# Squares, scales and scans of a streaming-encoder kernel issued earlier, a subtraction cut in eight, projections redistributed

## The chip, the cores and the metric

The kernel runs as one program on the 8 cores of one Trainium2 chip. Every core computes its own 512 of the 4096 positions, but carries the recurrent state from the first position on, so the cores differ in data alone. The metric is the device time of the slowest core in microseconds; a run's number is one execution, and runs of one kernel are compared by their median.

## The reference

One layer (depth 1) over x of 4096 x 1024, all in float32:

```
h  = rmsnorm(x, pre_g);  p = h @ w_in                     # 1024 -> 3712 columns
ps = p + (previous position's p - p) * mu                 # token shift, the first 2176 columns
r, k, v, z_r = four times 512 columns; wd, ad = 64 columns each
decay = exp(-exp(-softplus(-(w0 + tanh(wd) @ w_up)) - 0.5));  a = sigmoid(a0 + ad @ a_up)
kk = k * k_k normalised per head;  k = k * (1 + (a - 1) * k_a)
for each position, 8 heads of 64 x 64:
    state = state * decay - (state @ kk) (kk * a) + v k;   y = state @ r
y_rwkv = (group_norm(y) + bonus(r, k, r_k) * v) * silu(z_r)
y_conv = silu(layer_norm(depthwise_conv31(u * sigmoid(g)))) * silu(z_c)
out = x + rmsnorm([y_rwkv, y_conv] @ w_out, post_g)
```

## The kernel before

**Phases.** `own_phase` projects the core's own positions; `state_phase` runs the recurrence over all 4096 positions; `y_phase` and the output phase finish the core's 512. The change lies in `state_phase` alone. It cuts the positions into 32 tiles of 128 (two chunks of 64) and works in slots s = -4 to 32. In slot s three tiles are in hand: e = s + 1 (rates, decays, normalised keys), i = s (the triangular inverse that replaces the step-by-step rule inside a chunk) and c = s - 1 (the state carried over its two chunks). Below, "odd" and "even" are the parity of s.

**Engines and order.** Each engine has one program, written out in its block, and works strictly in order: `slot(s)` of the scalar, gpsimd, vector and tensor blocks. Semaphores tie them. Names of steps: "lora_w" and "lora_a" (low-rank products for decay and rate), "L", "ak0", "ak1" (products of A with B and K), "y0", "y1" (what a chunk reads from the state), "bkT0", "bkT1" (four transposes of BK each), "x00" to "x11", "kk" (sums of squares of keys), "q2" to "q16" and "u2" to "u16" (four levels of the inverse: `level_q`, `level_u`; `turn` transposes U on VectorE between them), "s0", "s1" (state products), "vT" (transposes of v), "q32", "d32" (`off_q`, `off_d`) and "rs".

**Ring.** Every step takes the next of six PSUM banks in the order of `slot_steps` (L638 and after). TensorE may fill a step's bank only when the step six places before it is drained, and `before_fill` waits for that.

**Projections.** A block m is 256 positions; its input xT is split into a rounded part (`xhi`, ScalarE, L967) and a remainder (`xlo`, POOL, `low`, L1038), and nine units of 128 columns are projected with three products per 128 rows: 24 matmuls a unit (L1351). Even slots issue five units (120 matmuls), odd ones four (96). They are filler on TensorE: `fill(point)` issues them up to the share that FILL_SHARES gives each of 12 points, here a twelfth each. At the same points, `hook(point)` on the other engines handles units that are complete: VectorE scales by the row norm (`raw_unit`, L1150), ScalarE multiplies twice (`keep_unit`, L871 and L872), POOL mixes neighbouring positions (`mix_unit`, L1032 to L1034). Two PSUM banks hold the projections, so a unit waits for the scaling of the unit two before.

**Row norms.** `square(m, j)` on ScalarE (L864) squares half of x in place and accumulates its sum, in an odd slot at hooks 3 and 5. `scales(m)` on VectorE makes the reciprocal root by an integer guess and three Newton steps on 128 x 2 numbers, each piece waiting for the one before (L1157, L152, L155, L159, L162, L165), and two diagonal matrices (L1162). It is a generator; `tick()` runs its next piece, and after `level_d` what is left. TensorE multiplies the diagonals by ones (step "rs", L1560, last of an odd slot), and ScalarE copies the result to `rsb` (L1000). The block's x arrives by a DMA that the sync engine issues when POOL's subtraction is done; the next xT when the squares are.

**The start of a slot.** ScalarE: tanh of lora_w (L894) and lora_a (L898), copy of y0 (L902), a square (L905), two more passes for the rates (L907, L910), copies of A (L919) and of bkT0 and bkT1 (L926). POOL: k0 (L1057), the decay logs (L1061), k_mod and the product of rate and key (L1065, L1067). VectorE: masks of L and ak (L1185 to L1202), then four scans of the decay logs (L1209), then `take_x(0)` (L1216), "kk" (L1241, L1243), the level-2 mask, `take_state(0)` (L1227, L1232). TensorE's state product "s0" reads what `take_x(0)` writes, "y1" what `take_state(0)` writes; "q16" waits for `level_u(8)` (L1257).

Of the kernel before, what the change touches and what calls it, by code (L numbers as in the profile page):

```python
# [19 lines left out]
KB = D // P  # L20
# [612 lines left out]
FILL_SHARES = (10, 10, 10, 10, 10, 10, 10, 10, 10, 10, 10, 10)  # L633
# [3 lines left out]
def slot_steps(s, tiles):  # L637
# [5 lines left out]
             ("s1", c and s < tiles), ("u8", i), ("q16", i), ("vT", i), ("u16", i), ("q32", i), ("d32", i),  # L643
             ("rs", s % 2 and 0 <= (s + 3) // 2 < tiles // 2)]
# [3 lines left out]
def state_phase(nc, shapes, inp, kept, first):  # L648
    cst, load_shapes = shapes
    tag, tiles = "b", SEQ // TT  # L650
    with ExitStack() as ctx:
# [202 lines left out]
        def _(act):  # L854
            ch = Chain(act, ech)
            act.wait_ge(g_loaded, 16)
            def square(m, j):

                if j == 0:
                    act.wait_ge(n_loaded, 16 * (m + 1))  # L860
                    if m >= 1:

                        act.wait_ge(rs_ready, 2 * m)
                act.activation(xn[:, j], xn[:, j], ACT.Square, accum_out=ss[:, 0, j:j + 1]).then_inc(ss_ready, 1)  # L864
# [14 lines left out]
            def slot(s):  # L879
# [77 lines left out]
                squared = s % 2 and 0 <= (s + 3) // 2 < blocks  # L957
                if squared:
                    square((s + 3) // 2, 0)
# [9 lines left out]
                if squared:  # L969
                    square((s + 3) // 2, 1)  # L970
# [3 lines left out]
                if has_i:  # L974
# [5 lines left out]
                    ring.drained(last, ("vT", s))  # L980
                hook(9)
# [15 lines left out]
                if ("rs", s) in ring.at:  # L997
                    m = (s + 3) // 2
                    ring.wait_filled(act, ("rs", s))
                    ring.drained(act.activation(rsb[:, m % 2], ring[("rs", s)][:, 0:RB], ACT.Copy), ("rs", s))  # L1000
# [6 lines left out]
            act.wait_ge(setup, 2)  # L1007
            for s in slots[1:]:
                slot(s)
# [3 lines left out]
        def _(pool):  # L1013
# [22 lines left out]
            def low(m):  # L1036
                pool.wait_ge(hi_ready, m + 1)
                pool.tensor_tensor(xlo[:, m % 2], xt[:], xhi[:, m % 2].bitcast(F32), SUB).then_inc(lo_ready, 1)  # L1038

            def slot(s):  # L1040
# [22 lines left out]
                if has_e:  # L1063
                    pool.wait_ge(t1_ready, e + 1)
# [53 lines left out]
        def _(v):  # L1118
# [45 lines left out]
            def slot(s):  # L1164
# [41 lines left out]
                if has_e:  # L1206
                    v.wait_ge(aff_ready, e + 1)
                    for p in range(NP):
                        last = v.tensor_tensor_scan(cum[:, p], cst("run"), cum[:, p], 0.0, MUL, ADD)  # L1209
                    last.then_inc(cum_ready, 1)  # L1210
# [23 lines left out]

                hook(1)
                if has_c:
                    take_x(0)
                if has_e:
# [5 lines left out]
                hook(2)  # L1244

# [735 lines left out]
```

## Time and profile before

| | |
|---|---|
| median of 3 runs | 1636.8 us (1625.04, 1636.8, 1637.04) |
| the profiled execution's own time | 1631.53 us |
| its span, slowest core (core 1) | 1629.7 us |
| spans of the other cores | 1601.9 to 1619.9 us |
| TensorE busy in matmuls | 1352.0 us, 83% |
| VectorE, ScalarE, POOL busy | 957.3, 752.7, 610.2 us |
| slots of the state phase | 33 to 42 us each, slot 11 from 706.2, slot 12 from 743.0, slot 13 from 777.8 us |

All rows below are of core 1. Times are from the span's start. The granted clock is the share of TensorE's full speed: 1.00 is 2.4 GHz, 0.50 is 1.2 GHz, and a value between is a mean over a stretch that has both. A wait is idle time of the engine just before an instruction, put down to the instruction that ended it. Matmuls are pipelined, so a group's printed end can lie after the next one's start.

### The profile page before, as it was taken

Reading aid. Unit: us, or ns where it says so; the run is one execution under the profiler, and the core shown is the slowest. Engines: PE = TensorE matmul, PEld = TensorE weight load, DVE = VectorE, ACT = ScalarE, POOL = GpSimd, SP = SyncE. Lnnn points to the kernel's source line nnn. Section 1 sums busy time; section 2 is a strip of 40 time slices with the busy share of each in tenths; the row PEclk is TensorE's granted clock in tenths of the full one; section 3 lists DMA queues with packets and bytes.
Section 4 is the critical chain, followed back from the end, with each engine's and each line's share of the span. In section 5 each row is a group of like instructions: output and inputs, shape, how many; then the busy total and the mean of one; then the engine's idle time right before and its main releaser. Section 6 shows DMA issues by size and latency. Waiting matters only on the chain. (4 is left out here: it accounts for less than half of the span.)

```text
span 1629.7 us, 69069 instructions; the slowest of 8 cores (1601.9 to 1629.7 us)
## 1 busy us (share of the span) xinstructions
PE 1352.0 (83%) x31034; PEld 1217.5 (75%) x31034; DVE 957.3 (59%) x1981; ACT 752.7 (46%) x1718; POOL 610.2 (37%) x801
## 2 busy tenths in 40 slices
PE   4787655999898989888998999889998999865958
PEld 3677545888788878778888888788888888754736
DVE  1799934455556656556555666556656655543172
ACT  3232234655455645445554555445556654411151
POOL 1465603544343535434343435344443533301040
PEclk8888766889798989989897999789999988755669
DMA  7311414110000001010000000000100111218311
GB/s 142 104 53 46 149 46 135 43 55 30 29 29 30 29 29 32 27 54 30 29 29 29 29 29 30 29 29 29 55 30 29 43 35 46 87 39 261 132 65 52
DMA packets 59814, 90.71 MB, mean 56 GB/s; under 512 B 34144, under 2 KB 37216, under 8 KB 57472
## 3 DMA queue, kind: packets, MB, share of 16 engines
q1 hardware_dynamic: 59520, 86.28, 17.2%
q8 instruction: 246, 4.03, 1.0%
q14 instruction: 48, 0.39, 0.1%
HBM read 72.62 MB, written 13.65 MB: 53 GB/s over the span
## 5 line engine op out<-in xcount | busy, mean ns | idle before, releaser
L1351 PE MATMUL b_pj<-b_x_hi,b_w_hi 128*128 128x256 f32 x1152 | 353.8, 307 | 35.0 <-DVE b_w_lo L1124 34.0
L1351 PE MATMUL b_pj<-b_x_lo,b_w_hi 128*128 128x256 f32 x1152 | 352.3, 306 | 0.0
L1351 PE MATMUL b_pj<-b_x_hi,b_w_lo 128*128 128x256 f32 x1152 | 351.9, 305 | 0.0
L1351 PEld LDWEIGHTS b_pj<-b_x_hi,b_w_hi 128*128 128x128 f32 x1152 | 234.0, 203 | 42.7 <-issue 26.5
L1351 PEld LDWEIGHTS b_pj<-b_x_lo,b_w_hi 128*128 128x128 f32 x1152 | 233.9, 203 | 5.0
L1351 PEld LDWEIGHTS b_pj<-b_x_hi,b_w_lo 128*128 128x128 f32 x1152 | 232.9, 202 | 5.3
L871 ACT ACTIVATE b_keep<-b_raw,b_mu 128x256 f32<-128x256 f32 x144 | 73.2, 508 | 302.2 <-DVE b_raw L1150 301.0
L1032 POOL COPY b_carry<-b_raw 128x1 f32<-128x1 f32 x144 | 29.9, 208 | 390.2 <-ACT b_raw L872 389.9
L593 PE MATMUL a_pj<-a_x_hi,a_w_hi 128*128 128x272 f32 x320 | 103.9, 325 | 48.1 <-DVE a_raw L547 28.1
L1150 DVE TENSOR_TENSOR b_raw<-b_pj,b_rs 128x256 f32<-128x256 f32 x144 | 60.1, 418 | 123.0 <-PE b_pj L1351 120.9
L1387 PE MATMUL b_bank<-b_U,b_L_T 32*32 32x16 f32 x8192 | 100.5, 184 | 31.9 <-DVE b_U L1257 21.5
L1387 PEld LDWEIGHTS b_bank<-b_U,b_L_T 32*32 32x32 f32 x8192 | 86.9, 111 | 51.9 <-DVE b_U L1257 27.1
L593 PEld LDWEIGHTS a_pj<-a_x_hi,a_w_hi 128*128 128x128 f32 x320 | 70.3, 220 | 51.5 <-issue 51.5
L1209 DVE TENSOR_TENSOR_SCAN b_log_W<-shape_consts_state,b_log_W 128x128 f32<-128x128 f32 x128 | 103.8, 870 | 4.7 <-POOL b_log_W L1061 3.7
L593 PE MATMUL a_pj<-a_x_hi,a_w_lo 128*128 128x272 f32 x320 | 101.3, 316 | 0.0
L593 PE MATMUL a_pj<-a_x_lo,a_w_hi 128*128 128x272 f32 x320 | 101.2, 316 | 0.0
L1232 DVE TENSOR_TENSOR b_X_V<-b_S_sum,b_W_end 64x256 f32<-64x256 f32 x126 | 92.6, 735 | 3.0
L1257 DVE TENSOR_TENSOR b_U<-b_U,b_bank 128x128 f32<-128x128 f32 x128 | 36.5, 285 | 95.5 <-PE b_bank L1402 95.3
L1033 POOL TENSOR_TENSOR b_mix<-b_raw,b_keep 128x255 f32<-128x255 f32 x144 | 91.5, 635 | 0.0
L1249 DVE TENSOR_TENSOR b_Q<-b_bank,shape_consts_state 128x128 f32<-128x128 f32 x128 | 36.7, 287 | 87.6 <-PE b_bank L1387 85.6
L1065 POOL TENSOR_TENSOR b_k_mod<-b_k_mod,b_mix 128x512 f32<-128x512 f32 x32 | 42.7, 1334 | 118.1 <-ACT b_k_mod L910 118.1
L1402 PE MATMUL b_bank<-b_Q,b_U_T 32*32 32x16 f32 x6144 | 78.7, 185 | 9.2 <-issue 8.8
(213 smaller groups left out, 3214.8 us busy)
## 6 DMA issues: line engine op xcount, KB each, us to landing
b_xT<-in_xT_seen SPq DMA_DIRECT2D x16, 1024.0 KB, 5.1
b_xT<-in_x_seen SPq DMA_DIRECT2D x16, 1024.0 KB, 5.1
a_w<-in_w_units SPq DMA_DIRECT2D x20, 512.0 KB, 3.6
out_w<-in_w_out SPq DMA_DIRECT2D x8, 512.0 KB, 14.8
b_mix<-in_w_prefix SPq DMA_DIRECT2D x5, 576.0 KB, 10.1
a_xT<-in_xT_own SPq DMA_DIRECT2D x4, 544.0 KB, 9.7
a_x<-in_x_own SPq DMA_DIRECT2D x1, 2048.0 KB, 15.0
own_mix<-a_mix SPq DMA_DIRECT2D x8, 256.0 KB, 2.6
```

Source lines behind the costliest of these rows:

```text
L593: last = pe.matmul(pj[b][h][:], w[:, st, kb], x[:, kb, hs], start=kb == 0 and n == 0, stop=kb == KB - 1 and n == 2)
L871: act.activation(keep[:, g % 2], raw[:, g % 2], ACT.Copy, scale=mq[:, o:o + 1])
L1033: pool.tensor_tensor(out[:, 1:], past[:, b, 0:RB - 1], keep[:, b, 1:], ADD)
L1065: pool.tensor_tensor(km[:], km[:], mixed_units(U_K, e, NP), MUL).then_inc(km_ready, 1)
L1150: v.tensor_tensor(raw[:, g % 2], pj[g % 2][:], rsb[:, m % 2], MUL).then_inc(raw_ready, 1)
L1209: last = v.tensor_tensor_scan(cum[:, p], cst("run"), cum[:, p], 0.0, MUL, ADD)
L1232: last = v.tensor_tensor(every_second(nxt, par), T[half(par)], bc(WE[half(par), c % 3, :, ck], HD), MUL)
L1249: ring.drained(v.tensor_tensor(Q[:], ring.blocks((f"q{b}", s), QB // 2), over(cst(f"level{b}"), NH), MUL), (f"q{b}", s))
L1257: ring.drained(v.tensor_tensor(cols, cols, u, ADD), (f"u{b}", s))
L1351: last = pe.matmul(pj[g % 2][:], w[:, kb, cs], x[:, m % 2, kb], start=kb == 0 and n == 0, stop=kb == KB - 1 and n == 2)
L1387: last = pe.matmul(out[rows, j], LD[rows, j], cols[rows, j], start=True, stop=True)
L1402: last = pe.matmul(out[rows, j], ut[rows, j], Q[rows, j], start=True, stop=True)
```

## The change

Five edits, all in `state_phase`. The shares of projections become 0, 20, 0, 20 and eight times 10: none between "y0" and "bkT0" nor between "kk" and "q2", double behind "bkT1" and "s0". Step "rs" moves ahead of level 16's second half ("u16"), on TensorE, on ScalarE and in the ring. Both squares of a block are issued at the end of the even slot before, behind hook 11 (the first block's before slot -3). On VectorE one scan comes before `take_x(0)` and three after it; the ticks start behind the scans, and the rest of `scales` is run before `level_u(8)`. POOL waits for `cum_ready` before k_mod, and its subtraction is eight instructions of 256 columns, one per row block.

```diff
-FILL_SHARES = (10, 10, 10, 10, 10, 10, 10, 10, 10, 10, 10, 10)
+FILL_SHARES = (0, 20, 0, 20, 10, 10, 10, 10, 10, 10, 10, 10)
...
-             ("s1", c and s < tiles), ("u8", i), ("q16", i), ("vT", i), ("u16", i), ("q32", i), ("d32", i),
-             ("rs", s % 2 and 0 <= (s + 3) // 2 < tiles // 2)]
+             ("s1", c and s < tiles), ("u8", i), ("q16", i), ("vT", i), ("rs", s % 2 and 0 <= (s + 3) // 2 < tiles // 2),
+             ("u16", i), ("q32", i), ("d32", i)]
... ScalarE: `square(m, j)` at hooks 3 and 5 of odd slots goes; `rsb` is copied ahead of hook 9
+            def squares(m):
+                act.wait_ge(n_loaded, 16 * (m + 1))
+                if m >= 1:
+                    act.wait_ge(rs_ready, 2 * m)
+                for j in range(2):
+                    act.activation(xn[:, j], xn[:, j], ACT.Square, accum_out=ss[:, 0, j:j + 1]).then_inc(ss_ready, 1)
                 hook(11)
+                if s % 2 == 0 and s > first_slot and 0 <= m < blocks:
+                    squares(m)
... POOL
-                pool.tensor_tensor(xlo[:, m % 2], xt[:], xhi[:, m % 2].bitcast(F32), SUB).then_inc(lo_ready, 1)
+                for kb in range(KB):
+                    last = pool.tensor_tensor(xlo[:, m % 2, kb], xt[:, kb], xhi[:, m % 2, kb].bitcast(F32), SUB)
+                last.then_inc(lo_ready, 1)
                 if has_e:
+                    pool.wait_ge(cum_ready, e + 1)
                     pool.wait_ge(t1_ready, e + 1)
... VectorE: scan(p) is one of the four scans
+                scan(0)
                 hook(1)
                 if has_c:
                     take_x(0)
+                for p in range(1, NP):
+                    scan(p)
+                tick()
                 if has_e:
                     ring.wait_filled(v, ("kk", s))
... one tick after each of hook(2), take_state(0), hook(3), level_u(2), turn(2), level_q(4), take_x(1), hook(5),
... level_u(4), turn(4), level_q(8); then
                 if has_c:
                     take_state(1)
                 hook(7)
+                for _ in steps:
+                    pass
                 level_u(8)
... TensorE: the "rs" product stands between the "vT" transposes and fill(9)
```

## Rows read from the trace of the kernel before

**Rows 1.** The page: granted clock in 40 slices, in tenths.
```profile
PEclk8888766889798989989897999789999988755669
```

**Rows 2.** Stretch of the steady state phase: length, busy time by engine, granted clock, DMA share, GB/s.
```profile
407.00:1397.00 990.00, 895.22 (x24899) 811.68 (x24892) 600.06 (x1411) 528.91 (x1292) 407.48 (x618) 0.91 0.10 33
```

**Rows 3.** Waits of TensorE: total us, times, longest.
```profile
PE b_bank L1371 <- DVE b_X_V L1216: 37.2, 30, 2.2
...
PE b_bank L1560 <- DVE b_diag L1162: 29.4, 15, 2.9
...
PE b_bank L1387 <- DVE b_U L1257: 21.5, 27, 1.1
```

**Rows 4.** Stretches, first and last of even starts (14), odd middles (15), odd openings (15).
```profile
371.10:376.60 5.50, 5.50 (x112) 4.88 (x116) 0.46 (x2) 2.56 (x9) 1.21 (x2) 0.50 0.02 3
...
1326.20:1331.70 5.50, 5.50 (x133) 4.82 (x134) 1.04 (x4) 2.59 (x10) 1.28 (x2) 0.69 0.02 3
...
345.00:355.00 10.00, 10.00 (x208) 8.95 (x212) 4.04 (x13) 3.59 (x11) 2.11 (x5) 0.58 0.02 4
...
1371.50:1381.50 10.00, 10.00 (x196) 9.12 (x197) 4.16 (x12) 2.60 (x9) 2.42 (x5) 0.50 0.32 95
...
333.90:344.90 11.00, 9.36 (x258) 8.55 (x256) 9.11 (x19) 9.48 (x25) 5.22 (x7) 1.00 0.01 3
...
1360.40:1371.40 11.00, 9.44 (x261) 8.60 (x256) 9.02 (x18) 9.49 (x25) 5.22 (x7) 0.96 0.08 29
```

**Rows 5.** Timeline at the end of slot 11: start, length, engine, line.
```profile
741.12 0.97 DVE L1162 TENSOR_SCALAR b_diag<-shape_consts_state,b_ss 128x128 f32<-128x128 f32 x2
...
742.14 0.93 PE L1560 MATMUL b_bank<-b_diag,shape_consts_state 128*128 128x128 f32 x4 [1.95 <-DVE b_diag L1162]
```

**Rows 6.** The line of the squares: ns shortest/median/longest.
```profile
L864 ACT ACTIVATE b_xT<-b_xT x32: 1040/1046/1057, 267.1 to 1311.9; 128x1024 f32<-128x1024 f32 x32
```

**Rows 7.** Timeline of ScalarE, start of slot 11.
```profile
706.57 0.49 ACT L872 ACTIVATE b_raw<-b_raw,b_mu 128x256 f32<-128x256 f32 x1
707.40 1.14 ACT L894 ACTIVATE b_log_W<-b_bank,b_vec 128x128 f32<-128x128 f32 x4 [0.34 <-PE b_bank L1473]
708.41 1.16 ACT L898 ACTIVATE b_tanh_a<-b_bank,b_vec 128x128 f32<-128x128 f32 x4
...
714.41 1.05 ACT L926 ACTIVATE b_B_K<-b_bank 128x512 f32<-128x512 f32 x2
```

**Rows 8.** Timeline of TensorE in slot 11: y0, then the transposes behind eight projections.
```profile
708.95 0.69 PE L1371 MATMUL b_bank<-b_X_V,b_A_Ak 128*64 128x64 f32 x16
...
710.62 1.03 PE L1506 MATMUL b_bank<-shape_consts_state,b_BK 128*128 128x128 f32 x8
```

**Rows 9.** The scans: all of them in ns, slot 11's four, and POOL's product beside them.
```profile
L1209 DVE TENSOR_TENSOR_SCAN b_log_W<-shape_consts_state,b_log_W x128: 390/425/1520, 288.4 to 1406.8; 128x128 f32<-128x128 f32 x128
...
713.14 3.26 DVE L1209 TENSOR_TENSOR_SCAN b_log_W<-shape_consts_state,b_log_W 128x128 f32<-128x128 f32 x4
...
712.87 1.26 POOL L1065 TENSOR_TENSOR b_k_mod<-b_k_mod,b_mix 128x512 f32<-128x512 f32 x1 [3.07 <-ACT b_k_mod L910]
```

**Rows 10.** The root's first pieces (ns), and slot 12's state products beside POOL's subtraction.
```profile
L1157 DVE TENSOR_SCALAR b_ss<-b_ss x16: 168/1169/1177, 269.4 to 1313.0; 128x2 f32<-128x2 f32 x16
...
L152 DVE TENSOR_SCALAR b_ss<-b_ss x16: 169/1120/1210, 269.6 to 1314.3; 128x2 int32<-128x2 int32 x16
...
766.60 3.33 DVE L1232 TENSOR_TENSOR b_X_V<-b_S_sum,b_W_end 64x256 f32<-64x256 f32 x2
...
764.65 4.56 POOL L1038 TENSOR_TENSOR b_x_lo<-b_xT,b_x_hi 128x2048 fp32r<-128x2048 f32 x1
```

**Rows 11.** The page: POOL's operation on 255 columns (busy us, mean ns, idle before).
```profile
L1033 POOL TENSOR_TENSOR b_mix<-b_raw,b_keep 128x255 f32<-128x255 f32 x144 | 91.5, 635 | 0.0
```

**Rows 12.** The x blocks' DMA, from issue to landing.
```profile
DMA to landing us min/median/max: 4.8/5.1/6.7
```

More of the change, by code:

```diff
@@ L980, in slot @@
                     ring.drained(last, ("vT", s))
+                if ("rs", s) in ring.at:
+                    ring.wait_filled(act, ("rs", s))
+                    ring.drained(act.activation(rsb[:, (s + 3) // 2 % 2], ring[("rs", s)][:, 0:RB], ACT.Copy), ("rs", s))
                 hook(9)
@@ L1007, in _ @@
             act.wait_ge(setup, 2)
+            squares(0)
             for s in slots[1:]:
@@ L1205, in slot, with scan @@
                 hook(0)
-                if has_e:
-                    v.wait_ge(aff_ready, e + 1)
-                    for p in range(NP):
+                def scan(p):
+                    if has_e:
+                        if p == 0:
+                            v.wait_ge(aff_ready, e + 1)
                         last = v.tensor_tensor_scan(cum[:, p], cst("run"), cum[:, p], 0.0, MUL, ADD)
-                    last.then_inc(cum_ready, 1)
+                        if p == NP - 1:
+                            last.then_inc(cum_ready, 1)
                 def take_x(ck):
@@ L1244, in slot @@
                 hook(2)
+                tick()
                 def level_q(b):
@@ L1290, in slot @@
                     take_state(0)
+                tick()
                 hook(3)
+                tick()
                 level_u(2)
+                tick()
                 hook(4)
                 turn(2)
+                tick()
                 level_q(4)
+                tick()
                 if has_c:
                     take_x(1)
+                tick()
                 hook(5)
+                tick()
                 level_u(4)
+                tick()
                 hook(6)
@@ L1548, in slot @@
                     ring.filled(last, ("vT", s))
-                fill(9)
-                level_u(16)
-                fill(10)
-                off_q()
-                fill(11)
-                off_d()
                 if ("rs", s) in ring.at:
@@ L1561, in slot @@
                     ring.filled(last, ("rs", s))
+                fill(9)
+                level_u(16)
+                fill(10)
+                off_q()
+                fill(11)
+                off_d()
             early = projections(first_slot + 2)
```

27 lines of the change are left out of this document (removed).

## The prediction

> **What bounds the kernel now.** I read the busy shares and the row of the granted clock first, then the waits of TensorE, then the clock in cut-out stretches, and last the timeline of slots 11 and 12. TensorE's clock falls again and again in the middle of the span [rows 1]. In the steady part of the state phase, 407 to 1397 us, TensorE is busy 895 of 990 us, at a mean granted clock of 0.91 [rows 2]. No other engine is above 61% there. So the phase is as long as TensorE's program, plus the time TensorE stands, plus what the lower of its two clock levels (1.2 instead of 2.4 GHz) costs. The change moves no product out of the kernel; it can act only through those last two.
>
> Three waits recur: for the state product on `take_x(0)`, for the "rs" product on the diagonals, and for the level-16 product on `level_u(8)`; together 37.2 + 29.4 + 21.5 = 88.1 us [rows 3]. The clock is the fourth loss. The 5.5 us from the "rs" product on have a mean clock between 0.50 and 0.73 in all 14 even slots from slot 2 on (mean of the 14: 0.65); the 10 us behind `take_x(0)`'s wait in the odd slots between 0.50 and 1.00 (mean of 15: 0.75) [rows 4]. Time at half clock does half the work, so a stretch loses its length times (1 - clock): 5.5 x 0.35 = 1.9 us and 10 x 0.25 = 2.5 us. Rows 4 also show the mechanism: the first 11 us of the odd slots, before that wait, run at 1.00 in 13 of 15.
>
> **The "rs" product ahead of level 16.** In slot 11 the last diagonal is made after `level_d`, and TensorE stands 1.95 us at the slot's end before it [rows 5]. After the change the 13 pieces of the reciprocal root are spread from the scans to `take_state(1)`, the diagonals come before `level_u(8)`, and TensorE multiplies them only after the transposes of v, some 3 us later. Cover: level 8, a share of projections and level 16. The wait of 29.4 us goes, and with it most of the low clock behind it (1.9 us x 14 = 27; I take 24, leaving 3 for falls with another cause). The diagonals (0.97 us) now stand before `level_u(8)`, whose result level 16 waits for.
>
> **The squares ahead.** Two squares of 1.05 us, each with the read of its accumulator behind it [rows 6], leave the middle of the odd slots, where ScalarE is often idle, and stand at the end of the even ones, behind the last unit's scaling. That scaling ends in slot 11 at 707.06 and the tanh of the decay starts at 707.40 [rows 7]: only 0.34 us are free. Two squares with their reads take at least 2.1, I take 2.25, so everything on ScalarE at an odd slot's start comes 1.9 us later: tanh of the decay until 710.45, tanh of the rates until 711.5, and the first of the two copies of B and K, which ends half way through its row at about 715.0, until 716.95. Queued behind: POOL's decay logs (the scan starts at 713.1, still covered), Y and the exponentials. TensorE meets this twice. "bkT0" takes the bank of "lora_w" and "bkT1" that of "lora_a" (six steps apart), and with the first share of projections at zero they are wanted from 709.6, when y0 is through, not from 710.62 [rows 8]: TensorE waits 0.9 and then 0.65 us. The state product takes bkT0's bank. By the new order it is wanted at 716.0 (transposes until 711.9, 16 projections at 0.13 to 0.14, then x0, kk and level 2 at about 0.65 each) and the bank is free at 716.95: another 0.95. In even slots, without squares, bkT waits for nothing and the state product about 0.3. Bounds for an odd slot: 0 if ScalarE's queue turns out covered, 3.5 if bkT1's wait and the copy's add up without overlap; I take 2.5, since each term is a bank whose holder stands in rows 7.
>
> **Scans around `take_x(0)`.** The four scans take 3.26 us [rows 9], though the median one takes 0.425; POOL's product of k_mod, 1.26 us, lies over them. With POOL waiting for `cum_ready` four take 1.7, and only one stands before `take_x(0)`. `take_x(0)` then starts when its product is there (714.8 in slot 11 by the new order) and ends 0.8 later, before the state product is wanted. The 37.2 us go; what takes their place is ScalarE's copy, counted above. But POOL's two products now start at the last scan's end, where VectorE goes on to the first two pieces of the root.
>
> **What that collision costs.** Today these pieces, which read two numbers per lane, lie beside POOL's products of BK and have a median of 1.17 and 1.12 us, with 0.17 as their shortest [rows 10]. Moved, they lie beside POOL's other two. Three scans end at 716.9; with both pieces held, the reciprocal and the mask, level 2 is ready at 719.8, just as its second product wants it, and `take_state(0)` (1.6 us) at 721.4, 1.0 after y1 is wanted. If neither is held nothing is lost. The bounds are 0 and 1.0; I take 0.5 per odd slot. The added POOL wait itself is hidden: behind it stand k_mod, the mask of L (needed next slot), unit 0's mixing and BK, which starts 9 us later.
>
> **POOL's subtraction in eight.** In slot 12 VectorE's two products of `take_state(1)` take 3.33 us because they end with POOL's 4.56 us subtraction, and TensorE then waits 1.1 us for level 16 [rows 10]. Eight pieces at the 0.635 of the nearest row, of 255 columns [rows 11], take 5.1, so POOL is busy 0.5 longer, hidden, and VectorE is held for one piece. Of 21.5 us 17 go; 4.5 stay, the diagonals in odd slots among them. The x block lands 4.8 to 6.7 us after its issue [rows 12], which in slot 12 is at 769.3: before 776.6 with the half microsecond added. The squares start behind the last scaling, which ends 0.9 us into slot 11 and so at about 778.7 for slot 13. The margin is 2 us, less what the even slot gets shorter.
>
> **The ten shares.** The number of projections is the same. Zero at y0 and at level 2, double at bkT and at the state product: a unit that was complete at share 2 is complete at share 3, so one scaling leaves VectorE's path ahead of the level-2 mask. The price is longer runs of small products. The row nearest to it, eight transposes of 128 columns inside slot 11's first 11 us, stands at clock 1.00 [rows 4, 8]: cost zero.
>
> The Trainium skill ("TensorE: Matmul & The Clock Gate", Part 4: PE-mode transpose) says that transposes do not count as TensorE activity in the way products do. By it the new run from the slot's end to the last transpose would let the clock fall in every slot; no row before shows such a run, and rival D prices it.
>
> **Sum** over 15 pairs of slots. Waits: -88.1, +37.5 (2.5 x 15), +4.5 (0.3 x 15), +7.5, +4.5 = -34. Clock: -24 at even starts; -9 for the rest (0.09 of 990 us is 89, of which rows 4 explain 27 and 37; a third of the remaining 25 stands behind the shrinking wait for level 16); +7 behind the new waits of odd slots (3.0 instead of 2.5 us); +4 for middles of even slots = -22. Together -56. The profiled execution took 1631.5 us: 1575. It lies 5 under the median of the runs shown, two of which agree at 1637; for the median I say **1578**.
>
> **Rivals.**
> B, better: ScalarE's delay is covered (its copies take idle time I count as chain), so 2.5 becomes 0.7 per odd slot (-27), and with no wait over 1 us the odd middle keeps half of what it loses (1.5 instead of 3.0 us, -22). 1631.5 - 56 - 49 = 1526. For it: the openings of odd slots, which have no wait over 1 us, hold 1.00 [rows 4]. Against: three short waits lie close together.
> C, the queue decides: the squares push the whole chain, 3.5 per odd slot, VectorE is held twice (1.0 more), the odd slot's clock falls from bkT on (1.3 us more per pair): -56 + 15 + 8 + 20 = -13, 1618. For it: only 0.34 us are free in rows 7. Against: W, which waits for the scans, has 1 us to give.
> D, slower: one mechanism, the clock in the run of small products. If it falls in every slot's opening, the 24 + 9 us are not gained and each even slot loses a further 3.4 us, between the 2.5 us that odd middles lose on average and the 5.0 of the lowest (10 us at 0.50): 1631.5 - 34 + 51 = 1648. It decides from 3 us per pair upward. For it: the longer run, and the rule above. Against: rows 4 at 1.00.
> E, it does not do what it says: x lands late, the squares wait, the diagonals come no earlier relative to their product: 1632.
>
> **Chances.** Forecast (1555 to 1600) 0.50; B 0.17; C 0.13; D 0.13; E 0.07. Under 1% (16 us) a difference cannot be told from none. Faster by more: forecast, B and half of C, 0.74; within: the rest of C, E and the mildest part of D, 0.14; slower 0.12. The range leaves D's worse part and B's better part out: 1530 to 1628.
>
> **What would show it.** The wait at the "rs" product is gone, and even slots' first 5 us run above 0.9. TensorE's waits name ScalarE's tanh (L894, L898) at the transposes and its copy (L926) at the state product, in odd slots alone. Scans take about 0.43 each, the root's first two pieces still about 1.1. `take_state(1)`'s products fall under 1.5 us in even slots. Wrong if the transposes of odd slots wait under 0.3 us (B), if low clock appears in even slots before level 2 (D), or if squares start after x lands instead of after the last scaling (E).

## The result, and the profile after

The changed kernel takes 1523.0 us (median of 4 runs, 1506.6 to 1528.2) against 1634.2 for the kernel before on the same chip: ratio 0.931, interval 0.923 to 0.940. In some executions the cores of one die run at a lower clock and the time is some per cent longer; ratios leave these out. The gain is 111 us where 59 were forecast, and the time lies 7 us below the range. In the two profiled executions it is 125 us (1631.5 and 1506.6). The side is that of rival B, and so nearly is the number (1526); the cause is only partly B's.

The page of after: span, busy time by engine, granted clock in 40 slices in tenths.

```profile
span 1504.8 us, 69213 instructions; the slowest of 8 cores (1493.0 to 1504.8 us)
...
PE 1267.1 (84%) x31034; PEld 1147.2 (76%) x31034; DVE 897.6 (60%) x1981; ACT 748.2 (50%) x1718; POOL 642.5 (43%) x913
...
PEclk9798885799999999999999999999999999656679
```

TensorE runs the same products, but its busy time falls from 1352 to 1267 us, because fewer of them run at half clock. The slices between the slow start and the end now read 9 without a break [rows 1].

Stretches of after, core 4, with the columns of rows 2 (start and end; length; PE, PEld, DVE, ACT, POOL busy; granted clock; DMA share; GB/s): the state phase; first and last of 14 even starts; first and last of 15 odd middles.

```profile
407.00:1280.00 873.00, 823.42 (x24736) 749.87 (x24736) 542.12 (x1398) 517.55 (x1274) 423.83 (x697) 0.98 0.11 37
...
365.80:371.30 5.50, 5.50 (x175) 4.97 (x174) 3.38 (x8) 4.23 (x14) 2.51 (x5) 1.00 0.01 3
...
1216.70:1222.20 5.50, 5.50 (x174) 4.98 (x173) 3.44 (x8) 4.26 (x13) 2.51 (x5) 1.00 0.01 3
...
345.30:355.30 10.00, 10.00 (x344) 9.17 (x344) 7.22 (x24) 4.57 (x13) 5.58 (x10) 1.00 0.02 4
...
1260.80:1270.80 10.00, 10.00 (x345) 9.07 (x344) 6.04 (x14) 3.12 (x10) 6.15 (x12) 1.00 0.40 123
```

The mean clock is 0.98 instead of 0.91 [rows 2]: (1 - clock) times length is 17 us instead of 89. All 14 even starts stand at 1.00 (0.65 before), and the odd middles, behind their waits, at 1.00 in nine of 15 and 0.83 in six (0.75 before) [rows 4].

TensorE's waits in the state phase of after (total us, times, longest). The last line is that of before, for level 16's products:

```profile
PE b_bank L1377 <- ACT b_B_K L926: 16.3, 29, 0.9
...
PE b_bank L1512 <- ACT b_log_W L894: 7.8, 12, 0.7
PE b_bank L1393 <- DVE b_U L1265: 7.5, 16, 0.8
...
PE b_bank L1512 <- ACT b_tanh_a L898: 4.5, 12, 0.4
...
PE b_bank L1377 <- DVE b_X_V L1235: 4.2, 4, 1.8
...
PE b_bank L1387 <- issue: 10.2, 9, 2.0
```

The "rs" wait is gone and that on `take_x(0)` fell from 37.2 to 4.2 us [rows 3]. In their place stand ScalarE's tanh and copy, as forecast, and no wait of the first four lines is over 0.9 us. "issue" in the last line means that no semaphore ended the idle time: TensorE stood in the middle of the 64 products of a level. On these products the cores of before have 5.7 to 11.6 us of it, those of after 0.8 to 2.9. I overlooked this loss; it comes back below.

Slot 11 of after (starts at 660.59). ScalarE, then TensorE, then VectorE and POOL: start, length, engine, line, in brackets the wait before.

```profile
661.35 1.04 ACT L864 ACTIVATE b_xT<-b_xT 128x1024 f32<-128x1024 f32 x1
662.39 1.04 ACT L864 ACTIVATE b_xT<-b_xT 128x1024 f32<-128x1024 f32 x1
663.55 1.15 ACT L894 ACTIVATE b_log_W<-b_bank,b_vec 128x128 f32<-128x128 f32 x4
664.57 1.16 ACT L898 ACTIVATE b_tanh_a<-b_bank,b_vec 128x128 f32<-128x128 f32 x4
670.35 1.06 ACT L926 ACTIVATE b_B_K<-b_bank 128x512 f32<-128x512 f32 x2
...
664.75 0.66 PE L1512 MATMUL b_bank<-shape_consts_state,b_BK 128*128 128x128 f32 x4 [0.74 <-ACT b_log_W L894]
665.78 0.66 PE L1512 MATMUL b_bank<-shape_consts_state,b_BK 128*128 128x128 f32 x4 [0.38 <-ACT b_tanh_a L898]
671.06 0.69 PE L1377 MATMUL b_bank<-b_X_V,b_B_K 128*64 128x64 f32 x16 [0.89 <-ACT b_B_K L926]
...
667.23 0.42 DVE L1211 TENSOR_TENSOR_SCAN b_log_W<-shape_consts_state,b_log_W 128x128 f32<-128x128 f32 x1
669.79 1.05 DVE L1211 TENSOR_TENSOR_SCAN b_log_W<-shape_consts_state,b_log_W 128x128 f32<-128x128 f32 x3
670.76 0.14 DVE L1157 TENSOR_SCALAR b_ss<-b_ss 128x2 f32<-128x2 f32 x1
671.25 0.97 DVE L152 TENSOR_SCALAR b_ss<-b_ss 128x2 int32<-128x2 int32 x1
...
684.34 0.84 DVE L1162 TENSOR_SCALAR b_diag<-shape_consts_state,b_ss 128x128 f32<-128x128 f32 x2
...
670.92 1.27 POOL L1065 TENSOR_TENSOR b_k_mod<-b_k_mod,b_mix 128x512 f32<-128x512 f32 x1 [5.52 <-DVE b_log_W L1211]
```

The squares stand ahead of the tanh [rows 7]; the tanh starts 3 us into the slot instead of 1.2. POOL's product of k_mod waits for the scans and lies beside the root's second piece, not beside them [rows 9]. The diagonals are done at 685.2, and TensorE multiplies them at 686.58 without a wait [rows 5]. Over the whole of after, in ns (shortest/median/longest):

```profile
L1157 DVE TENSOR_SCALAR b_ss<-b_ss x16: 141/143/169, 269.8 to 1193.9; 128x2 f32<-128x2 f32 x16
L152 DVE TENSOR_SCALAR b_ss<-b_ss x16: 116/974/985, 270.0 to 1194.4; 128x2 int32<-128x2 int32 x16
L1211 DVE TENSOR_TENSOR_SCAN b_log_W<-shape_consts_state,b_log_W x128: 395/401/426, 292.8 to 1288.7; 128x128 f32<-128x128 f32 x128
L1036 POOL TENSOR_TENSOR b_x_lo<-b_xT,b_x_hi x128: 717/739/1840, 245.9 to 1177.1; 128x256 fp32r<-128x256 f32 x128
```

No scan is held any longer (longest 426 ns, 1520 before [rows 9]). Of the root's first two pieces only the second is [rows 10].

**Where the time came from.** Single rows of one core are a thin base here, so I took from both traces, for slots 3 to 26 of all eight cores, the slot's length, the waits, and the time at half clock (its half is my estimate of what it costs). Means in us; those of the waits at the transposes are over the 80 of 96 slots in which the trace has them:

```
                          before even / odd      after even / odd
length of a slot            35.57 / 37.62          32.53 / 32.56
time at half clock           3.52 / 8.14            0.39 / 1.77
wait of the state product    0.86 / 1.57            0.25 / 0.86
wait at the transposes          0 / 0                  0 / 1.09
wait for level 16            0.78 / 0.67               0 / 0.47
wait at "rs"                    - / 1.91               - / 0
idle, no semaphore           0.75 / 0.80            0.68 / 0.33
```

A pair of slots is 8.1 us shorter. Half of the low clock (5.83 before, 1.08 after) makes 4.75 of them, the rest of the slot's time 3.35. Over 15 pairs that is 71 + 50 = 121 of the 125 us.

### The profile page after: what moved, and what is told of

The parts are those of the page before. It is cut to its first block and busy times, and to the rows that moved or that the text cites. A ratio compares the mean times of both kernels' runs of the same rounds, so it can differ in the third digit from the quotient of the medians.

```text
span 1504.8 us, 69213 instructions; the slowest of 8 cores (1493.0 to 1504.8 us)
## 1 busy us (share of the span) xinstructions
PE 1267.1 (84%) x31034; PEld 1147.2 (76%) x31034; DVE 897.6 (60%) x1981; ACT 748.2 (50%) x1718; POOL 642.5 (43%) x913
## 5 line engine op out<-in xcount | busy, mean ns | idle before, releaser
L1357 PE MATMUL b_pj<-b_x_hi,b_w_hi 128*128 128x256 f32 x1152 | 340.7, 296 | 38.6 <-POOL b_x_lo L1036 33.1
L1357 PE MATMUL b_pj<-b_x_hi,b_w_lo 128*128 128x256 f32 x1152 | 343.3, 298 | 0.7 <-issue 0.7
L1357 PE MATMUL b_pj<-b_x_lo,b_w_hi 128*128 128x256 f32 x1152 | 343.6, 298 | 0.0
L1357 PEld LDWEIGHTS b_pj<-b_x_hi,b_w_hi 128*128 128x128 f32 x1152 | 226.9, 197 | 41.1 <-POOL b_x_lo L1036 33.3
L1357 PEld LDWEIGHTS b_pj<-b_x_lo,b_w_hi 128*128 128x128 f32 x1152 | 226.6, 197 | 5.5
L1357 PEld LDWEIGHTS b_pj<-b_x_hi,b_w_lo 128*128 128x128 f32 x1152 | 226.3, 196 | 5.5
L1393 PE MATMUL b_bank<-b_U,b_L_T 32*32 32x16 f32 x8192 | 96.7, 182 | 9.0 <-DVE b_U L1265 7.5
L1036 POOL TENSOR_TENSOR b_x_lo<-b_xT,b_x_hi 128x256 fp32r<-128x256 f32 x128 | 101.0, 827 | 2.3 <-ACT b_x_hi L964 2.3
L1235 DVE TENSOR_TENSOR b_X_V<-b_S_sum,b_W_end 64x256 f32<-64x256 f32 x126 | 97.6, 775 | 3.0
L456 POOL TENSOR_TENSOR a_w_lo<-a_w,a_w_hi 128x1024 fp32r<-128x1024 f32 x20 | 54.4, 2722 | 87.2 <-ACT a_w_hi L374 87.2
```

The costliest lines, as they stand in the source:

```text
L456: pool.tensor_tensor(wlo[:, st], wst[:, st], whi[:, st].bitcast(F32), SUB).then_inc(wlo_ready, 1)
L1036: last = pool.tensor_tensor(xlo[:, m % 2, kb], xt[:, kb], xhi[:, m % 2, kb].bitcast(F32), SUB)
L1235: last = v.tensor_tensor(every_second(nxt, par), T[half(par)], bc(WE[half(par), c % 3, :, ck], HD), MUL)
L1357: last = pe.matmul(pj[g % 2][:], w[:, kb, cs], x[:, m % 2, kb], start=kb == 0 and n == 0, stop=kb == KB - 1 and n == 2)
L1393: last = pe.matmul(out[rows, j], LD[rows, j], cols[rows, j], start=True, stop=True)
```

## The experiments

Sixteen kernels ran. "Changed" and "before" name the kernel that is edited; "equal shares" is the old FILL_SHARES of twelve times 10. Ratios are to the kernel before, with the interval; the changed kernel stands at 0.931. Waits and low clock are means over the eight cores, slots 3 to 26, in us per slot.

**1. Changed, equal shares.**

```diff
-FILL_SHARES = (0, 20, 0, 20, 10, 10, 10, 10, 10, 10, 10, 10)
+FILL_SHARES = (10, 10, 10, 10, 10, 10, 10, 10, 10, 10, 10, 10)
```

> The changed kernel with the twelve equal shares of before. Theory P (the size of a single wait decides about the clock): equal shares put 8 or 10 projections in front of the transposes, so the wait there (0.74 us in odd slots) nearly goes; the wait of the state product for ScalarE's copy stays at about 0.8 in odd slots and none in even ones. No single wait over 1 us, so the clock stays near 0.99 in the state phase; 1515 to 1535 us, the same as the change within 1%. Theory Q (the doubled projections beside the waits hold the clock): the middles of odd slots fall to 0.75 to 0.85 again, 1550 to 1575.

Measured: 1504.3 us, 0.920 (0.913 to 0.926). The clock does not fall back: 0.15 us low in even slots, 0.42 in odd ones, less than in the changed kernel. The state product waits 0.55 in odd slots. A pair of slots takes 63.98 us instead of 65.08. By the medians the new shares thus cost some 19 us, by the slots 17; the two intervals overlap a little. The theory that the doubled projections hold the clock fell.

**2. Changed, all four scans before `take_x(0)`, POOL not waiting for `cum_ready`.**

```diff
-                scan(0)
+                for p in range(NP):
+                    scan(p)
...
-                    pool.wait_ge(cum_ready, e + 1)
```

> The changed kernel with all four scans ahead of take_x(0) and without POOL's wait for cum_ready. Both theories: scans take 3.3 us again, take_x(0) ends at about 10.6 us into the slot, and the state product waits about 2.0 us in even slots (0.25 now) and 1.1 in odd ones (0.87 now): +1.9 us per pair, +30. P adds: the 2 us wait in even slots brings half clock behind it as the 1.6 us wait did in odd slots before (2.5 us per slot, +37), 1580 to 1600 in all. Q adds nothing, since the projections stay doubled there: 1545 to 1560.

Measured: 1576.0 us, 0.963 (0.954 to 0.971). The wait on `take_x(0)` is back; of its slowest core:

```profile
PE b_bank L1375 <- DVE b_X_V L1218: 44.2, 19, 2.8
```

On average the state product waits 2.42 us in even slots, and the clock is low for 3.41 there. With nothing projected between "kk" and level 2, `take_x(0)` is wanted earlier than in the kernel before, so in this kernel the scans' order and POOL's wait are worth 53 us together; experiment 12 takes the wait alone away.

**3. Changed, with squares, pieces of the root and "rs" where they were.**

```diff
-                if s % 2 == 0 and s > first_slot and 0 <= m < blocks:
-                    squares(m)
...
+                if squared:
+                    square((s + 3) // 2, 0)
... the second behind hook 5, the ticks from level 4 on, "rs" last
```

> The changed kernel with squares, pieces of the root and the rs product where they were before; shares, scans, POOL's wait and the eight pieces as changed. The rs wait of 1.9 us at the end of odd slots returns (+29) with the low clock behind it (P: +27; Q: also, as no projections stand there), ScalarE's delay goes, so that bkT does not wait and the state product waits 0.25 in odd slots as in even ones (-1.9 us per pair, -28), level 16 waits a little longer (+7). P: 1550 to 1565. If the clock before fell for another reason than waits, it stays up and this gives 1525 to 1535.

Measured: 1574.6 us, 0.962 (0.954 to 0.970). Its waits and its clock:

```profile
PE b_bank L1568 <- DVE b_diag L1164: 29.0, 15, 2.9
...
PE b_bank L1379 <- ACT b_B_K L926: 14.0, 30, 0.8
...
PEclk9797775799999989899889999999998999755669
```

The 29 us at "rs" return, with 3.11 us low in even slots, 3.04 of it in their first 5 us, and 4.32 in odd ones, 3.0 of it from 25 us on. TensorE also stands in level 16 again, 0.5 to 2.5 us in 40 of 96 odd slots, where the changed kernel has none over 0.5 us.

**4. Changed, ScalarE late: two copies of half a block ahead of the squares.**

```diff
+                for j in range(2):
+                    ch.link(act.activation(xn[:, 0], xn[:, 0], ACT.Copy))
                 for j in range(2):
                     act.activation(xn[:, j], xn[:, j], ACT.Square,
```

> The changed kernel with two copies of half a block in place, one after the other, ahead of the squares, so that ScalarE's queue at the start of an odd slot is longer by about 2 us. Output is unchanged. Both theories: the transposes wait 2.7 to 3.0 us instead of 0.74, +32 over 15 pairs. P adds half clock behind a wait of this size in every odd slot (2 to 3 us each, +30 to +45): 1585 to 1605. Q adds nothing: 1550 to 1560. If ScalarE's delay were covered, nothing would change (1523).

Measured: 1570.1 us, 0.959 (0.949 to 0.969). The transposes wait 2.5 us in odd slots, y1 0.77, and the low clock rises from 1.77 to 3.96. The longest wait at the tanh is now 2.9:

```profile
PE b_bank L1514 <- ACT b_log_W L896: 35.1, 14, 2.9
```

**5. Before, with the squares, pieces and "rs" moved, and nothing else.** The part of the change that experiment 3 leaves out: the squares, the ticks and "rs".

> The kernel before with the squares, the pieces of the root and the rs product moved as in the change, and nothing else: equal shares, four scans first, no POOL wait, the subtraction whole. Waits: rs gone (-29), transposes 0 to 0.2, state product 0.9 in even and 1.1 to 1.6 in odd slots as before, level 16 0.7 in even slots. Clock at the start of even slots 1.00 (-27). Theory P (the single wait decides): the state product's wait in odd slots is still over 1 us and keeps half clock behind it, 2 to 5 us per odd slot; 1560 to 1580. If half clock behind that wait lasts about 5 us again, equal shares are what makes it last; if 3.4 us, it was something else.

Measured: 1529.9 us, 0.939 (0.935 to 0.943). The chain of the norm (two of the five edits and the ticks of a third) gives 100 us by itself, of 111 in all; my forecast for it, 1560 to 1580, was too high. Its clock and waits:

```profile
PEclk9798885899999999989999999989999998656679
...
PE b_bank L1373 <- DVE b_X_V L1216: 23.1, 19, 2.6
...
PE b_bank L1389 <- DVE b_U L1261: 19.4, 27, 1.2
```

Low clock is 0.75 and 0.85 per slot, although all scans still stand before `take_x(0)`. The state product's wait in odd slots fell from 1.57 to 0.74 all the same. Its timeline shows why; VectorE and POOL of core 5 in slot 12 (starts 697.6) and slot 13 (731.5):

```profile
704.73 3.13 DVE L1208 TENSOR_TENSOR_SCAN b_log_W<-shape_consts_state,b_log_W 128x128 f32<-128x128 f32 x4
...
704.31 1.27 POOL L1062 TENSOR_TENSOR b_k_mod<-b_k_mod,b_mix 128x512 f32<-128x512 f32 x1 [3.25 <-ACT b_k_mod L910]
...
738.15 1.37 DVE L1208 TENSOR_TENSOR_SCAN b_log_W<-shape_consts_state,b_log_W 128x128 f32<-128x128 f32 x4
...
739.73 1.28 POOL L1062 TENSOR_TENSOR b_k_mod<-b_k_mod,b_mix 128x512 f32<-128x512 f32 x1 [3.41 <-ACT b_k_mod L910]
```

In the even slot POOL's product falls on the scans, which take 3.13 us. In the odd slot the squares make ScalarE late, POOL's product comes 8.2 us into the slot instead of 6.7, and the scans are through by then in 1.37. The delay that I booked as a cost alone also takes away a collision.

**6. Before, with the new shares alone.**

```diff
-FILL_SHARES = (10, 10, 10, 10, 10, 10, 10, 10, 10, 10, 10, 10)
+FILL_SHARES = (0, 20, 0, 20, 10, 10, 10, 10, 10, 10, 10, 10)
```

> The kernel before with the new shares alone. take_x(0) still ends behind 3.3 us of scans, so TensorE, which issues fewer projections ahead of it, waits longer for the state product: 2.0 to 2.2 us in even slots (0.86 before), 2.5 to 2.9 in odd ones (1.57): +36 over 15 pairs. P adds half clock in even slots too, 1.7 us each (+25): 1680 to 1700. If doubled projections behind a wait bring the clock back sooner (theory Q in its weaker form), odd slots lose 1.7 instead of 2.7 us (-15).

Measured: 1681.1 us, 1.031 (1.026 to 1.036): slower.

```profile
PE b_bank L1371 <- DVE b_X_V L1216: 68.7, 30, 2.8
```

Cores 4 to 7 ran at a granted clock of 0.81 for 115 to 260 us of this execution, so the clock is read on cores 0 to 3: there the state product waits 2.2 us in even and 2.7 in odd slots, and the clock is low for 6.8 and 8.4 (3.52 and 8.14 before, over all cores). The new shares are harmful in both surroundings. That it is the zero before level 2, and not the one at y0, is what experiment 8 supports.

**7. Changed, equal shares, the squares behind the copies of BK in the odd slot.**

```diff
                     ring.drained(act.activation(FB[:, i % 2, ck], ring.pairs((f"bkT{ck}", s)), ACT.Copy), (f"bkT{ck}", s))
+                if s % 2 and 1 <= (s + 3) // 2 < blocks:
+                    squares((s + 3) // 2)
... the squares behind hook 11 go; the first ticks move behind take_state(0)
```

> The changed kernel with equal shares (which ran at 1504) and with the squares moved again, behind ScalarE's copies of the transposes in the odd slot itself, and the first piece of the root behind take_state(0)'s hook. Both theories: tanh of the decay is no longer late, so the state product's wait in odd slots falls from 0.55 to about 0, take_state(0) is not held by the root's second piece; W and the masks come 1.2 us later, hidden. -10 to -15: 1488 to 1498. If W's delay shows (the level-2 work waits for ScalarE), 1505 to 1515.

Measured: 1494.9 us (1494.1 to 1503.6), 0.918 (0.914 to 0.923): the fastest, though its interval overlaps that of experiment 1. The waits at the tanh are gone, and y1 waits 0.34 in even slots, as in experiment 1, and 0.35 in odd ones (0.15 there). Low clock is 0.02 and 1.55, and TensorE stands without a semaphore for 1.47 us per odd slot (0.57 in experiment 1).

**8. Changed, a small share before level 2.**

```diff
-FILL_SHARES = (0, 20, 0, 20, 10, 10, 10, 10, 10, 10, 10, 10)
+FILL_SHARES = (10, 10, 5, 15, 10, 10, 10, 10, 10, 10, 10, 10)
```

> The changed kernel with shares 10, 10, 5, 15 and then eight times 10: half of the level-2 share moved behind the state product, the transposes covered. Against equal shares (1504): the state product is wanted 0.6 us sooner and waits that much more in odd slots (1.1 us), y1 waits less (0.1 instead of 0.34 in even slots). P: a wait of 1.1 us with fewer projections beside it brings back some half clock; 1505 to 1525, between equal shares and the change.

Measured: 1516.3 us, 0.929 (0.924 to 0.934). The state product waits 0.97 in odd slots, the clock is low for 2.53 there. Half of the move at level 2, without the zero at y0, thus costs 12 of the 19 us, though its interval overlaps those of both neighbours.

**9. Changed, "rs" last again on TensorE and ScalarE, the diagonals still early.**

```diff
-             ("s1", ...), ("u8", i), ("q16", i), ("vT", i), ("rs", ...), ("u16", i), ("q32", i), ("d32", i)]
+             ("s1", ...), ("u8", i), ("q16", i), ("vT", i), ("u16", i), ("q32", i), ("d32", i), ("rs", ...)]
```

> The changed kernel with the rs product back at the end of the odd slot (on TensorE, ScalarE and in the ring), the diagonals as early as in the change. It tells the product's place from its readiness. Both theories: the diagonals are made 8 us before, so the product does not wait; nothing changes but the place of 0.6 us of work, 1515 to 1530. If the place itself mattered (the run of small products at the slot's end), the clock at the start of even slots would fall below 0.9 and the time rise to 1540 to 1550.

Measured: 1524.8 us, 0.932 (0.930 to 0.934): no difference. What counted is that the diagonals are ready, not where the product stands.

**10. Changed, equal shares, one copy ahead of the squares.** The diff of experiment 4 with `range(1)`, on equal shares.

> The changed kernel with equal shares (1504) and one copy of half a block in place ahead of the squares: ScalarE 1.1 us later in odd slots. Waits there: transposes 0.8 to 1.1 us (0 now), state product about 1.0 (0.55 now), together 1.3 to 1.6 more per odd slot (+20 to +24). Theory P (what matters is one wait over a size between 1.04 us, which held the clock in all even slots of p_norm, and 1.57, which did not in odd slots of the kernel before): no half clock, 1522 to 1532. If the sum of the waits in an opening matters (2.1 us here), half clock of 3 to 5 us per odd slot, 1545 to 1565.

Measured: 1515.9 us (1500.7 to 1536.3), 0.923 (0.917 to 0.929). In its profiled execution cores 0, 1, 6 and 7 ran at a granted clock of 0.81 for 123 to 299 us of slots 3 to 26. An odd slot has waits of 0.64 and 0.35 us at the transposes and 0.63 at the state product. Behind waits of 0.5 to 0.8 us at the state product the clock, full until then, fell in 9 of 76 slots (3 of 72 in experiment 1). On the undisturbed cores 2 to 5 it is low for 0.70 us per odd slot, in 10 of 48 of them (0.42 in experiment 1). Short waits in one slot thus do little more than one of them, and far less than the one of 1.5 us in experiment 13.

**11. Changed, equal shares, POOL's subtraction whole.**

```diff
-                for kb in range(KB):
-                    last = pool.tensor_tensor(xlo[:, m % 2, kb], xt[:, kb], xhi[:, m % 2, kb].bitcast(F32), SUB)
-                last.then_inc(lo_ready, 1)
+                pool.tensor_tensor(xlo[:, m % 2], xt[:], xhi[:, m % 2].bitcast(F32), SUB).then_inc(lo_ready, 1)
```

> The changed kernel with equal shares and the subtraction in one instruction. Both theories: VectorE's two products of take_state(1) take 3.2 us in even slots again and level 16 waits 0.72 us in them (0 now): +11, 1512 to 1520, clock unchanged.

Measured: 1512.7 us, 0.925 (0.923 to 0.927), 8 more than experiment 1, whose interval it overlaps, and 13 more than experiment 12, which also lacks POOL's wait and whose interval it does not. The even slots' wait for level 16 (0.87) returns.

**12. Changed, equal shares, POOL not waiting for `cum_ready`.** The second part of experiment 2's diff alone.

> The changed kernel with equal shares and without POOL's wait for cum_ready, one scan still ahead of take_x(0). POOL's products lie over the last three scans again (0.4 us each becomes 0.8 to 1.0), but these stand behind take_x(0): the state product does not wait more, and the root's second piece is not held. The level-2 mask comes about 0.5 us later in even slots and as now in odd ones; y1 waits up to 0.5 more in even slots. 1500 to 1512. If the wait for cum_ready is what removed the x wait, the state product waits 0.9 us again in even slots: 1515 to 1525.

Measured: 1499.7 us, 0.917 (0.914 to 0.920), so the added wait gains nothing once one scan stands before `take_x(0)`. The state product waits 0.03 us in even slots: the order of the scans suffices there.

**13 to 16. How long may the state product wait?** One (late1) or two (late2) copies of a spare tile of 512 columns on ScalarE ahead of the copies of BK, in every slot; once with equal shares (e) and once with the changed ones (c). One execution each, so one time and no interval.

```diff
                 if has_i:
+                    for _ in range(1):
+                        ch.link(act.activation(spare[:], spare[:], ACT.Copy))
                     for ck in range(2):
                         ring.wait_filled(act, (f"bkT{ck}", s))
```

> The changed kernel with equal shares and one copy of 512 columns (about 0.57 us) on ScalarE in every slot, ahead of the copies of the transposes. It delays the bank that the state product waits for: about 1.1 us of wait in odd slots, 0 to 0.1 in even ones; projections stand between kk and level 2. Theory P (size alone, border between 1.04 and 1.57): half clock in the third 5 us of odd slots under 0.5 us per slot, as 0.11 with equal shares. Theory R (small products around the wait count as well, so that projections beside it hold the clock): also under 0.5. If the border lies below 1.1, 1 to 2 us.

> The same with two copies: about 1.65 us of wait in odd slots, 0.2 to 0.5 in even ones, projections beside. P and R: the clock falls in most odd slots, as behind the 1.57 us before; half clock of 3 to 5 us per odd slot from 10 us on, and +20 to +30 in time over e_late1.

> The changed kernel (no projections between kk and level 2) with one copy: about 0.8 us of wait in even slots and 1.4 in odd ones. P: even slots keep the clock (under 0.3 us of half clock per slot between 5 and 15 us), odd ones lose some. R: even slots at 0.8 us lose as the odd ones do at 0.86 in the changed kernel (1.2 to 1.8 us of half clock), odd ones 3.4.

> The same with two copies: about 1.3 to 1.4 us in even slots, 2.0 in odd ones, no projections at level 2. P: even slots lose like a wait near the border (0 to 2 us of half clock), odd ones 3.4 or more. R: half clock of 3.0 to 3.4 us in every slot of both kinds, 1600 to 1620 us.

Measured, in that order: 1528.5, 1553.1, 1557.2 and 1587.0 us, the kernel before beside them at 1645.4. The state product's waits on each one's slowest core:

```profile
PE b_bank L1382 <- ACT b_B_K L930: 19.7, 15, 1.5
```
```profile
PE b_bank L1382 <- ACT b_B_K L930: 33.7, 30, 2.2
```
```profile
PE b_bank L1382 <- ACT b_B_K L930: 39.5, 30, 1.7
```
```profile
PE b_bank L1382 <- ACT b_B_K L930: 59.7, 30, 2.4
```

In e_late1 a copy of 0.57 us made the mean wait 1.31 instead of 0.55 and the low clock 4.42 instead of 0.42: an odd slot grew from 31.41 to 33.34 us. Three quarters of that wait are the 73 slots in which it is 1.5 us. All kernels together, counting only slots whose clock was full for the 5 us up to the wait, and of these the ones whose wait has about the length given; "low" is the time at half clock in some 10 us behind the wait:

```
projections between "kk" and level 2          none there (doubled behind)
kernel, slots     wait   fell        low us   kernel, slots    wait   fell       low us
before, even      0.9-1.0  0 of 85   0        changed, even    0.25    8 of 96   0.28
exp. 5, even      1.04     0 of 92   0        changed, odd     0.87   43 of 90   1.63
exp. 5, odd       0.7      4 of 79   0.17     c_late1, even    1.06   36 of 96   1.32
exp. 1, odd       0.7      3 of 72            c_late1, odd     1.65   51 of 80   2.47
e_late1, odd      1.5     57 of 73   4.64     c_late2, even    1.72   49 of 93   2.1
before, odd       1.6     61 of 79   4.85     c_late2, odd     2.3    69 of 76   4.2
e_late2, odd      2.1     65 of 75   6.44     exp. 2, even     2.4    88 of 92   3.3
```

How a fall looks: stretches of 5 us right behind the wait, e_late1 first, in slot 5 (a wait of 1.51) and in slot 19 (0.76).

```profile
483.40:488.40 5.00, 5.00 (x110) 4.57 (x111) 3.10 (x9) 3.65 (x11) 2.65 (x6) 0.69 0.02 5
951.00:956.00 5.00, 4.96 (x178) 4.51 (x180) 3.07 (x11) 3.64 (x11) 3.46 (x7) 1.00 0.03 8
```

At 2.4 GHz about 178 products fit in, at 0.69 only 110. The changed kernel, slots 5 and 13, both behind a wait of 0.88 to 0.89:

```profile
474.00:479.00 5.00, 5.00 (x107) 4.68 (x104) 4.08 (x11) 3.16 (x10) 3.89 (x6) 0.66 0.01 3
739.50:744.50 5.00, 5.00 (x168) 4.64 (x168) 4.08 (x12) 3.00 (x10) 3.89 (x7) 1.00 0.01 3
```

What follows: with projections beside it, a wait up to 1.04 us costs its own length. Behind one of 1.5 us the clock falls in 57 of 73 slots, and a slot in which it falls takes 34.35 us against 31.80 in the 16 in which it holds: 2.6 us more. Half of its 7.2 us at half clock would be 3.6, so part of that is absorbed. The 1.04 us were measured in even slots and the 1.5 in odd ones; in odd slots alone, of four kernels, 3 of 18 waits of 1.0 to 1.45 us were followed by a fall. Without projections beside it the clock falls in half of the slots already at 0.87 and comes back sooner, once the doubled projections run: such a slot takes 33.36 us against 31.85.

## Why the prediction missed

**The step that failed** is the clock behind the new waits of the odd slots: "+7 behind the new waits of odd slots (3.0 instead of 2.5 us)". I treated three short waits like the one long wait they replaced. The odd middles lost 2.7 us per slot before and lose 0.8 now: -28 instead of +7, 35 us of the 66 that the sum is off (-56 against -122). Experiments 10 and 13 show the reason: short waits up to 0.64 us in one slot brought the clock down in 9 of 76 slots, one of 1.5 at the same place in 57 of 73. Rows 4 had held a hint that I used only for rival B: openings of odd slots without a long wait at 1.00.

**Ends of odd slots**, "-9 for the rest": -20. They lost 1.3 us per odd slot before and now almost nothing. I tied a third of that to level 16's wait for `level_u(8)`; the larger cause is another. Slot 19 of before, core 1: the sync engine's issue, TensorE in level 16, and 5 us of clock behind it.

```profile
1019.26 0.33 SPq L796 DMA_DIRECT2D b_xT<-in_xT_seen  x1
...
1023.85 0.68 PE L1387 MATMUL b_bank<-b_U,b_L_T 32*32 32x16 f32 x59 [1.03 <-DVE b_U L1257]
1026.48 0.30 PE L1387 MATMUL b_bank<-b_U,b_L_T 32*32 32x16 f32 x5 [1.96 <-issue]
...
1026.50:1031.50 5.00, 5.00 (x86) 4.70 (x87) 1.91 (x9) 1.61 (x4) 0.00 (x0) 0.50 0.02 5
```

TensorE stands 1.96 us behind the 59th of 64 products, and no semaphore ends it. This happens in 33 of the 96 odd slots (0.7 to 2.8 us each), in slots 9 and 19 on all eight cores, and in each slot always behind the same product. In all 33 it begins within 1.6 us of the end of the load of the next xT, 1 MB, and one packet of the DMA queue that the trace names "instruction" ended 1.2 to 1.6 us before TensorE went on. In 28 of the 33 the clock, full until then, fell; by half of the time at half clock behind these, an estimate, that is 12 of the 20 us. That load is issued when the squares are done. Squares ahead put it 2.5 to 7.5 us into the odd slot instead of 22 to 27, and these places are gone (none over 0.5 us); experiment 3 puts the squares back, and 40 are there again, with a fall behind 33. Experiment 5, which moves the norm's chain alone, has 2. So that chain is the cause, through the load that the squares release. That TensorE waits there for its own instructions, held up by the load, fits these rows but is argued: 45 other odd slots have such a packet at the load's end and no idle time in level 16. The forecast moved the squares and left out the load that follows them.

**Waits**, -34: the part of the slots outside the low clock shrank by 50, of which the waits for semaphores explain 47 and the idle time without one 8; the 5 too many are within what such sums can tell. The y1 term (0.5 per odd slot) measured 0.03, -7. ScalarE's delay (2.5) measured 1.95, -8. The rest of level 16 came to 7 instead of 4.5. The idle time without a semaphore was no term of the forecast.

**What held.** The "rs" wait went (1.91 to 0), and the clock of even slots brought 24 us against 24 - 4 forecast. ScalarE's queue is not covered: the transposes wait for L894 (0.74) and L898, the state product for L926 (0.87 for 0.95 in odd slots, 0.25 for 0.3 in even ones). The first half of rival B is therefore wrong, and its second half, that the odd middle keeps its clock with no wait over 1 us, right in the mean and stronger than B had it, though the clock still falls there in 43 of 90 slots. The four scans take 1.6 us; x landed in time, so E is out. The root's first piece is not held (0.14), the second is (0.97), one of the two that I priced. An eighth of the subtraction takes 0.739 us where 0.635 was taken, 5.9 in all instead of 5.1, and hides.

**The shares** I booked at zero, and they cost 17 to 19 us (experiment 1). The row of eight transposes at 1.00 was the wrong one to read: the cost is not in the transposes' run but at the state product, wanted sooner by the projections that no longer stand before it, where its wait meets no cover and the clock is more easily lost.

**Rival D** did not happen: even starts stand at 1.00 in all 14 of after. The rule of the Trainium skill ("TensorE: Matmul & The Clock Gate", Part 4: PE-mode transpose) would have let the clock fall there; this trace does not agree, at least for eight transposes among small products.

**Parts of the change**, as far as runs separate them: the norm's chain alone -100 (experiment 5), and 52 lost when it is taken out of the whole (experiment 3), so the parts do not add up freely; what lies between that kernel and experiment 1 (order of the scans, POOL's wait, the eight pieces) -26, of it the pieces 8 to 13 and POOL's wait nothing, which leaves the order of the scans for the rest, argued and not run alone; the shares +19. A kernel with equal shares beats both (experiments 1, 7 and 12, at 1495 to 1504 us).

**Open** is why the clock falls in one slot and not in the next behind waits of one length (43 of 90 at 0.87), and whether it is the missing projections or the doubled ones behind that make the changed kernel more sensitive; experiment 8, half way, lost it too (56 of 77 slots behind waits of about 1.15).

## What to carry to other kernels

When waits are exchanged, price each by its own length and by what the clock does behind it: here a wait of 1.5 us cost some 3.5 us on average (itself, and 2.6 in four slots of five), one up to 1 us with large products around it cost itself, and short ones in one slot little more than their sum. Read the clock behind every recurring wait of the trace before, since it tells which lengths the clock survives in this surrounding. When work is moved, follow the transfers that are issued when it is done: here the squares took a 1 MB load with them, and with it idle times of up to 2.8 us that no semaphore ended. Run the parts of a bundled change alone: here one chain gave 100 of 111 us and another edit cost 17 to 19.

## What the runs showed of the hardware

Delaying an engine can help: ScalarE late in odd slots moved POOL's product 1.5 us back and off VectorE's scans, which went from 3.13 to 1.37 us for four (experiment 5). The root's second piece, two numbers per lane, takes 0.97 us beside POOL's product and 0.12 at its shortest. The Trainium skill ("GPSIMD Engine Reference", Key points) says that POOL shares its SBUF interfaces with VectorE's instructions that have two SBUF inputs, and the scans, which have two, agree. Cutting POOL's 4.56 us subtraction into eight costs 1.35 us of POOL's time (8 x 0.739), and the pair of `take_state(1)`'s products takes 1.37 us in even slots (median of eight cores; the longest 1.94), where slot 12 of before has 3.33 [rows 10]. A load of 1 MB amid small products went with idle time of TensorE that no semaphore ended: 0.7 to 2.8 us in 33 of 96 odd slots.
